# Merge blocks split into a gate part and a branch part around the RWKV-7 state waits of a hybrid decoder layer

## The edit

A merge block is cut into `merge_gate` and `merge_branch`. In the RWKV chain the gate stays where the block was and the branch goes behind the state increments; the output products that need no result of the correction solve go ahead of the wait for it. In the GDN chain each r/k/v block is cut after 3 of its 16 contraction steps; two blocks more go ahead of the chain, so none is left behind it, and merge blocks 0 and 1 take that place, around the transposes of the GDN output. Gates and branches of blocks 8 and 9 are laid between the products of the chunks with themselves. Before these stand now 3, 2 and 1 merge blocks in other places: the boundaries are moved as `U_EXPS`, `U_PREP` and `U_STORE` show. The weight loads and the gating on POOL follow the new order; blocks 0 and 1 get output places of their own.

```diff
@@ pe_gdn and its constants
-        RKV_EARLY, RKV_PREP = 2, 7
+        RKV_EARLY, RKV_PREP = 2, 9
         RKV_CHAIN = RKV_EARLY + 4 + RKV_PREP
+        def rkv_part(pe, j, k0, k1):
+            n, m = N_RKV + j, M_RKV + j
+            if k0 == 0:
+                weights(pe, n)
+                pe.wait_ge(pev, m - 1)
+            w = ring[:, n % 4, :].rearrange("p (k n) -> p k n", k=KT)
+            for k in range(k0, k1):
+                mm = pe.matmul(psum[m % 2][:, 0:T], w[:, k, :], HT[:, k, :], start=k == 0, stop=k == KT - 1)
+            if k1 == KT:
+                mm.then_inc(pdone, 1)
...
+                rkv_part(pe, RKV_CHAIN + c, 0, 3)
                 pe.wait_ge(k_r, c + 1)
...
-                rkv_block(pe, RKV_CHAIN + c)
+                rkv_part(pe, RKV_CHAIN + c, 3, KT)
             for j in range(RKV_CHAIN + NC, 24):
                 rkv_block(pe, j)
+            merge_block(pe, 0)
             pe.wait_ge(k_n, 3)
             for g in range(4):
+                if g == 2:
+                    merge_gate(pe, 1)
                 if g >= 2:
                     pe.wait_ge(k_yd, g - 1)
...
+            merge_branch(pe, 1)
@@ act_gdn: the LoRA activations (tanh, two sigmoids) come here from the head of act_rest,
@@ and merge_evac of blocks 0 and 1 follows the last r/k/v evacuation
@@ stage boundaries
-        U_SUMS, U_BONUS, U_EXPS, U_PREP, U_STORE, U_CHAIN = 3, 5, 7, 10, 17, 20
+        U_SUMS, U_BONUS, U_EXPS, U_PREP, U_STORE, U_CHAIN = 3, 5, 6, 8, 18, 20
@@ pe_rest, products of the chunks with themselves
                 mm.then_inc(r_a, 1)
-            for u in range(U_PREP, U_CHAIN):
+                if c % 2 and c < 8:
+                    (merge_branch if c % 4 == 3 else merge_gate)(pe, U_PREP + c // 4)
+            for u in range(U_PREP + 2, U_CHAIN):
                 merge_block(pe, u)
@@ pe_rest, chain
                     tokens(c + 1)
-                merge_block(pe, FILL[c])
+                merge_gate(pe, FILL[c])
                 pe.wait_ge(r_sr, c + 1)
...
                 mm.then_inc(r_sa, 1)
-                if FILL2[c] is not None:
-                    merge_block(pe, FILL2[c])
+                if c:
+                    ... (the products of XR with RS, and those of rows 64:96 with VV, moved up)
                 pe.wait_ge(r_ss, c + 1)
...
                 mm.then_inc(r_up, 1)
                 if c:
-                    ... (the products of XR with RS, of rows 64:96 with VV, of rows 0:32 with SK)
+                    out_products(slice(0, 32), lambda h, q: SK[quad(h), q, :]).then_inc(r_yp, 1)
+                merge_branch(pe, FILL[c])
+                if FILL2[c] is not None:
+                    merge_block(pe, FILL2[c])
@@ act_rest, chain
-                merge_evac(act, FILL[c])
+                gate_evac(act, FILL[c])
                 act.wait_ge(r_sa, c + 1)
...
+                branch_evac(act, FILL[c])
+                if FILL2[c] is not None:
+                    merge_evac(act, FILL2[c])
@@ v_rest, chain
                 v.wait_ge(r_up, c + 1)
-                if c:
-                    v.wait_ge(r_yp, c)
```

More of the change, by code:

```diff
@@ L137, in per_channel @@
     return out
-N_SMALL, N_QKV, N_QUP, N_KVUP, N_Z, N_RKV, N_LORA = 0, 15, 39, 47, 51, 59, 83
+N_SMALL, N_QKV, N_QUP, N_KVUP, N_Z, N_RKV, N_FIRST, N_LORA = 0, 15, 39, 47, 51, 59, 83, 86
 N_MERGE = 86
 N_OUT = N_MERGE + 72
-M_SMALL, M_QKV, M_QUP, M_KVUP, M_Z, M_RKV, M_LORA = 0, 15, 39, 55, 75, 83, 107
+M_SMALL, M_QKV, M_QUP, M_KVUP, M_Z, M_RKV, M_FIRST, M_LORA = 0, 15, 39, 55, 75, 83, 107, 111
 M_MERGE = 131
@@ L157, in uses_with @@
         return M_KVUP + 5 * (n - N_KVUP) + 5
+    if n < N_FIRST:
+        return M_Z + n - N_Z + 1
     if n < N_LORA:
-        return M_Z + n - N_Z + 1
-    if n < N_MERGE:
+        return M_FIRST + (1, 4, 3)[n - N_FIRST]
+    if n < N_LORA + 3:
         return M_LORA + (16 if n == N_LORA else 24)
@@ L585, in act_gdn @@
             act.activation(stats[:, 40:56], stats[:, 24:40], ACT.Sqrt, scale=1.0 / 128, bias=con_("eps")).then_inc(k_nr, 1)
+            act.wait_ge(s_lr, 1)
+            act.activation(LR[0:64, 0, PAD:TP], LR[0:64, 0, PAD:TP], ACT.Tanh)
+            act.activation(LR[:, 1, PAD:TP], LR[:, 1, PAD:TP], ACT.Sigmoid)
+            act.activation(LR[0:32, 2, PAD:TP], LR[0:32, 2, PAD:TP], ACT.Sigmoid)
+            act.drain().then_inc(r_lr, 1)
             for j in range(RKV_CHAIN + NC, 24):
                 rkv_evac(act, j)
+            for u in range(2):
+                merge_evac(act, u)
         def invert(v, A, U, tmp, z):
@@ L802, in sp_rest, with load_w, pair_loads @@
         def sp_rest(sp, load):
+            win = w_in.rearrange("(k p) n -> p k n", p=128)
+            def load_w(n, src, k, width):
+                load(n, src, ring[:, n % 4, :].rearrange("p (k n) -> p k n", k=k))
+            def pair_loads(n, turn, pair):
+                b = BRANCHES[turn]
+                wb = w_branch[b].rearrange("(k p) n -> p k n", p=128)
+                gate = IN0_GATE + D * b + 256 * pair
+                load_w(n, win[:, :, gate:gate + 128], 16, 128)
+                load_w(n + 1, wb[:, :, 256 * pair:256 * pair + 256], 8, 256)
+                load_w(n + 2, win[:, :, gate + 128:gate + 256], 16, 128)
+            pair_loads(N_FIRST, 0, 0)
             load(N_LORA, w2, ring[0:64, N_LORA % 4, 0:BR])
@@ L806, in sp_rest @@
             load(N_LORA + 2, g2[128:160], ring[0:32, (N_LORA + 2) % 4, 0:BR])
[L807 to L823, removed]
             def last_load(n, src):
@@ L837, in sp_rest @@
             for turn in range(2):
-                for s in range(2):
-                    merge_loads(turn, s)
+                for pair in range(8):
+                    if turn or pair:
+                        pair_loads(N_MERGE + 24 * turn + 3 * pair, turn, pair)
             wb = w_branch[BRANCHES[2]].rearrange("(k p) n -> p k n", p=128)
@@ L868, in pe_rest @@
                 m += 1
-            for u in range(U_SUMS):
+            for u in range(2, U_SUMS):
                 merge_block(pe, u)
@@ L939, in pe_rest, with out_products @@
                 mm.then_inc(r_sa, 1)
-                if FILL2[c] is not None:
-                    merge_block(pe, FILL2[c])
+                def out_products(rows, rhs_of):
+                    for h in HEADS:
+                        q, o = place_of(h), psum[2 + h % 2][quad(h), 64 * (h // 8):64 * (h // 8) + 64]
+                        mm = pe.matmul(o, AM4[quad(h), c, q, rows], rhs_of(h, q), start=False, stop=rows.start == 0,
+                                       tile_position=(32 * (h // 2 % 4), 32 * (h // 2 % 4)), skip_group_check=True)
+                    return mm
+                if c:
+                    if c > 1:
+                        pe.wait_ge(r_yo, c - 1)
+                    pe.wait_ge(r_tk, min(c + 2, NC))
+                    for h in range(RH):
+                        o = psum[2 + h % 2][quad(h), 64 * (h // 8):64 * (h // 8) + 64]
+                        pe.matmul(o, XR[half(h), 0, h // 2, t], RS[half(h), h // 2, :], start=h < 8, stop=False,
+                                  tile_position=(64 * (h % 2), 32 * (h // 2 % 4)), skip_group_check=True)
+                    out_products(slice(64, 96), lambda h, q: VV[quad(h), c % 2, q, :])
                 pe.wait_ge(r_ss, c + 1)
@@ L1045, in weights1, with merge_loads_at, merge_products, merge_gate @@
             eng.wait_ge(wld[n % 4], 16 * (n // 4 + 1) + (16 if n % 4 == N_LORA % 4 else 0))
-        def merge_block(pe, u):
[L1049 to L1059, removed]
+        def merge_loads_at(u):
+            return N_MERGE + 3 * (u // 2) if u >= 2 else N_FIRST
+        def merge_products(u):
+            return M_MERGE + 2 * u if u >= 2 else M_FIRST + 2 * u
+        def merge_gate(pe, u):
+            n = merge_loads_at(u) + 2 * (u % 2)
+            weights1(pe, n)
+            wg = ring[:, n % 4, :].rearrange("p (k n) -> p k n", k=KT)
+            dense(pe, merge_products(u), [(128, SEQ, wg[:, k, :], HT[:, k, META:T], k == 0, k == KT - 1) for k in range(KT)])
+        def merge_branch(pe, u):
+            n, j = merge_loads_at(u) + 1, u % 2
+            weights1(pe, n)
+            wb = ring[:, n % 4, :].rearrange("p (k n) -> p k n", k=8)
+            dense(pe, merge_products(u) + 1, [(128, SEQ, wb[:, k, 128 * j:128 * (j + 1)], Y[:, BRANCHES[u // 16], k, :], k == 0, k == 7)
+                                              for k in range(8)])
+        def merge_block(pe, u):
+            merge_gate(pe, u)
+            merge_branch(pe, u)
         def last_merge_block(pe, u):
@@ L1100, in merge_pair @@
         def merge_pair(u):
+            if u < 2:
+                return Y[:, 2, u, :], Y[:, 2, 2 + u, :]
             if u < 32:
@@ L1104, in merge_pair, with gate_evac, branch_evac, merge_evac @@
             return Y[:, 0, u % 2, :], Y[:, 0, 2 + u % 2, :]
-        def merge_evac(act, u):
-            m = M_MERGE + 2 * u
+        def gate_evac(act, u):
             if u >= 2:
```

(19 more changed lines are left out.)

## The computation

```python
p = rmsnorm(x) @ W_in                       # all mixers' inputs and the gates
y_A = gated_deltanet(...)                   # "GDN": chunked delta rule, 8 heads
y_B = mla(...)                              # latent attention
y_C = rwkv7_time_mix(...)                   # 16 heads of 64, state S per head:
#   S = S*w_t + (S a_t) b_t^T + v_t k_t^T ;  y_t = S r_t
merged = sum_i sigmoid(gate_i) * (y_i @ w_branch[i])      # gate: K=2048, branch: K=1024
x = x + merged @ w_out
x = x + hierarchical_moe(rmsnorm(x))        # 32 experts, top 2 of one group
```

## Baseline

| | |
|---|---|
| time, median of three | 2435.55 us |
| time of the profiled execution, its span | 2434.46 us, 2432.6 us |
| busy: PE, PE weight load, DVE, ACT, POOL | 1992.7, 1437.5, 873.3, 429.0, 162.0 us |
| PE busy and DMA share of the 16 engines, 600 to 700 us (GDN chain) | 89.11 of 100 us, 0.30 |
| the same, 1000 to 1100 us (RWKV chain) | 83.80 of 100 us, 0.33 |
| the same, 1500 to 1600 us (experts) | 70.69 of 100 us, 1.01 |
| granted PE clock, 710 to 720 us, 750 to 760 us, 770 to 780 us | 1.00, 0.50, 1.00 |
| granted PE clock, 870 to 880 us, 890 to 900 us, 910 to 920 us | 1.00, 0.50, 1.00 |
| PE waits ahead of the transposes of the RWKV output (L973) | 4.6 us |
| the chain that ended last, by engine | PE 51%, DMA 33%, DVE 7% |

### Profiler output for the unedited kernel

The page is one execution under the profiler, slowest core; times in us unless marked ns, Lnnn a source line. Parts: engine busy times, 40 slices in busy tenths (PEclk is TensorE's granted clock), DMA queues, the critical chain, the costliest instruction groups (busy, mean ns, idle before and its releaser), DMA issues.

```text
span 2432.6 us, 40940 instructions
## 1 busy us (share of the span) xinstructions
PE 1992.7 (82%) x17382; PEld 1437.5 (59%) x17382; DVE 873.3 (36%) x1373; ACT 429.0 (18%) x863; POOL 162.0 (7%) x170
## 2 busy tenths in 40 slices
PE   7999999998999989888899998666666666666665
PEld 5999866767776878776799994222222222222222
DVE  5565552175235439200354344222222222222222
ACT  2100012330212210111234342111111111111101
POOL 0000000001000010211146310000000000000000
PEclk9999999999997989998999999888888888888887
DMA  5555442235323445432366578999999999999997
GB/s 165 152 156 172 130 138 70 74 100 141 88 72 94 132 122 155 127 88 71 105 191 204 201 258 341 420 422 422 422 422 422 422 422 422 422 422 422 422 422 291
DMA packets 355874, 592.65 MB, mean 244 GB/s; under 512 B 16992, under 2 KB 302176, under 8 KB 305552
## 3 DMA queue, kind: packets, MB, share of 16 engines
q1 hardware_dynamic: 332688, 565.97, 62.7%
q10 hardware_dynamic: 21792, 21.48, 2.6%
q0 software_dynamic: 1280, 3.54, 0.7%
HBM read 587.10 MB, written 3.87 MB: 243 GB/s over the span
## 4 chain that ended last, share of the span: by engine, by line
PE 51%; DMA 33%; DVE 7%; DVEq 3%; issue 2%; SPq 1%; ACT 1%; POOL 1%; POOLq 0%; ACTq 0%
PE bank L1942 26%; DMA arena<-in_e_up 19%; DMA arena<-in_e_down 12%; PE bank L1964 9%; PE bank L1628 4%; PE bank L1022 4%; DVE arena L602 1%; SPq L1547 1%; DVE arena L599 1%; DVEq L600 1%; PE bank L1654 1%; DVEq L647 1%; DVE arena L596 1%; DMA arena<-in_w_in 1%; DVEq L603 1%
## 5 line engine op out<-in xcount | busy, mean ns | idle before, releaser
L1942 PE MATMUL bank<-arena 128*128 128x256 f32 (+3 forms) x2944 | 694.1, 397 | 1.5 <-issue 1.5
L1942 PEld LDWEIGHTS bank<-arena 128*128 128x128 f32 (+2 forms) x2944 | 565.7, 195 | 123.6 <-issue 26.8
L1628 PE MATMUL bank<-arena 128*32 128x256 f32 x4096 | 321.9, 483 | 222.5 <-DMA arena<-in_e_up 222.5
L1628 PEld LDWEIGHTS bank<-arena 128*32 128x32 f32 x4096 | 164.0, 138 | 402.3 <-issue 226.4
L1840 DVE TENSOR_TENSOR arena<-arena,bank 128x512 f32<-128x512 f32 x264 | 169.7, 684 | 578.7 <-PE bank L1605 566.0
L2083 ACT ACTIVATE arena<-bank 128x256 f32<-128x256 f32 (+5 forms) x211 | 81.7, 388 | 905.1 <-PE bank L1942 657.4
L1654 PE MATMUL bank<-arena 128*32 128x512 f32 x1024 | 128.7, 623 | 68.6 <-DMA arena<-in_e_down 55.1
L1964 PE MATMUL bank<-tokens_upper,weights_upper 128*128 128x272 f32 (+2 forms) x592 | 172.9, 292 | 3.8 <-DVEq L2197 3.4
L1964 PE MATMUL bank<-tokens_lower,weights_upper 128*128 128x272 f32 (+2 forms) x592 | 172.2, 291 | 0.0
L1964 PE MATMUL bank<-tokens_upper,weights_lower 128*128 128x272 f32 (+2 forms) x592 | 172.0, 290 | 0.0
L1942 PE MATMUL bank<-parts_at 128*128 128x256 f32 x1152 | 137.7, 283 | 4.3 <-issue 4.3
(11 more groups left out here) (367 smaller groups left out, 1659.0 us busy)
## 6 DMA issues: line engine op xcount, KB each, us to landing
arena<-in_e_gate SPq DMA_DIRECT2D x64, 2048.0 KB, 29.4
arena<-in_e_up SPq DMA_DIRECT2D x64, 2048.0 KB, 32.8
arena<-in_e_down SPq DMA_DIRECT2D x64, 2048.0 KB, 31.0
arena<-in_w_in SPq DMA_DIRECT2D x116, 1024.0 KB, 5.2
arena<-in_w_branch SPq DMA_DIRECT2D x24, 1024.0 KB, 5.3
arena<-in_w_out ACTq DMA_DIRECT2D x16, 1024.0 KB, 7.6
arena<-in_w_q_up SPq DMA_DIRECT2D x8, 576.0 KB, 3.9
arena<-in_w_kv_up SPq DMA_DIRECT2D x4, 1024.0 KB, 4.9
```

The source lines that it names most:

```text
L1628: mm = pe.matmul(psum[2][32 * q:32 * q + 32, 0:256], XGT[:, b, jj, 32 * m:32 * m + 32], w[:, :, k, 128 * q:128 * q + 128], start=h == 0 an ...
L1942: mm = pe.matmul(psum[m % 2][0:rows, 0:cols], lhs, rhs, start=first, stop=last)
```

## Measured

New time over old: 0.9769, so faster.

The kernel after takes 2377.73 us, the median of four runs (2376.88 to 2383.43), against 2435.19 us before (median of four); the ratio is 0.9769 with a 95% interval of 0.9752 to 0.9786, that is 57.5 us less. The profiled execution of after is the slowest of its four (2383.43 us, span 2381.6 us), so the two traces stand only 51.0 us apart.

The account below looks back on a forecast made before the run. TensorE was taken to set the pace from about 600 to 1240 us, the DMA-bound expert stage behind moving with it; 19 + 13 + 7 + 12 + 8 + 6 - 5 = 60 us gave 2375 us, range 2352 to 2402.

Parts of the forecast that it names:

- seven terms of the sum: Whole changed stretch, about 600 to 1240 us: 19 + 13 + 7 + 12 + 8 + 6 - 5 = 60 us.
- the 12 us of clock behind the GDN norm: After the thin stretch there the clock falls to 0.50, costing 17 us; merge blocks in that stretch return some 12 us.
- 19 us for the waits: RWKV chain: branch and moved output products outlast the 1.9 us state wait and 0.5 us solve wait; 19 us go.
- 6 us for the clock in the filling blocks: RWKV chain: nine filling blocks take up to 12.87 us against 10.63, some 12 us, of which half may return.
- The GDN chain: Three of sixteen steps cover the 0.8 us waits, 6.6 us; two extra blocks cover the 6.1 us inverse wait; 13 us.
- The GDN norm and the last transposes: Merge blocks cover some 3 us of short norm waits; the branch covers most of 4.6 us before last transposes; 7 us.
- The self products: Chunks' self products idle 8.5 us and fall to half clock; merge pieces between them should give 8 us of both.
- The price, 5 us for the preparation on VectorE: Four merge blocks fewer between LoRA and self products: VectorE's preparation becomes as long as TensorE's work; 5 us taken off.
- The strongest case against the forecast: Preparation and exponentials, with 42 us less merge work, idle TensorE tens of us at half clock; near 2445 us; slower 0.03.

## Afterwards

### Why the prediction was right, and where it was not

The prediction was 2375 us, within 2352 to 2402; the kernel takes 2377.73 us, 57.5 us less than before, where the sum said 60. That the total came so close is in part luck. Of the seven terms of the sum one failed outright, the 12 us of clock behind the GDN norm, and four others were off in size or in place. By stages of the two profiled executions, which stand 51 us apart, the GDN chain with its norm gave 16.3 us (16 forecast), the stage of the low-rank products and the preparation none (7 forecast), the self products 12.8 us (8 forecast), and the RWKV chain to the last transposes 27.4 us (29 forecast), less 5.2 us for a longer wait at its start that was not foreseen.

**The main cause is the RWKV chain.** TensorE waited in each of eight chunks 1.9 us for the state update on VectorE and 0.5 us for the solve's copy on ScalarE. The branch (3.7 us) behind the state increments, and output products ahead of the wait for the solve, cover both. With the chain alone put back the kernel took 2408.86 us, 31.1 us more, which is over half of the 57.5 us (28.7 us within the chain by the traces), and both waits returned with 14.8 and 4.0 us. With only the output products put back it took 2389.03 us: the branch carries about 20 of the 31 us by the medians, and 24.1 of the 28.7 us by the traces. The forecast had 19 us for the waits and 6 us for the clock in the filling blocks. The waits are right; the clock's part was looked for in the wrong products. The nine filling blocks took 106.6 us before and about 103 us after, but 103.6 us with the chain put back too, so what they gained is not the chain's. Slower in the waiting kernel were the small products behind the wait: the token transposes took up to 1.54 us in place of 0.87 in all seven chunks that have them behind a wait, and the first products of a chunk 1.07 in place of 0.65 in three, together about 6 us. Idle time for which no wait is shown changed less: 9.3 us within the chain put back, 7.2 us in that of after.

The granted clock of 10 us windows was 0.83 to 0.84 in seven of the fifteen between 1000 and 1150 us with the chain put back, and 0.66 in one more; in the kernel after it was below 1.00 in three, each at or behind idle time of 1.8 or 3.4 us for which no wait is shown (a third idle time, of 2.0 us, left it at 1.00). From 1000 to 1020 us, with the same small products and no idle time, it was 1.00. So the small products of this chain do not bring the clock down by themselves; it fell only behind idle time. The Trainium skill, "TensorE: Matmul & The Clock Gate", section "HAM oscillation — how this bites in real kernels", describes a kernel in which idle time between bursts of products, there for DMA, brings the clock down again ahead of each burst. This trace agrees in the pattern, with idle times of 1.9 us for VectorE and of up to 1.9 us more for no wait that is shown.

**The GDN chain gave what was forecast, 13 us.** Three contraction steps of the next block ahead of the 0.8 us wait: with the blocks in one piece the kernel took 7.9 us more, and the wait returned with 8.3 us in nine chunks (forecast 6.6). The cut into two pieces gains 0.69 us of each 0.82. Two blocks more ahead of the chain cover the wait for its stored inverse: with seven in place of nine it took 6.4 us more, and the 6.1 us returned. In its trace the kernel with the blocks in one piece comes to the RWKV chain 6.8 us later than the kernel after, but leaves it 1.1 us earlier; a part of that is the wait described under the self products, which was 3.1 us shorter there.

**The GDN norm and the last transposes: half right, 7 us forecast.** The short waits at the norm (about 3 us) are gone. The wait ahead of the last transposes is not: 4.6 us before, 4.3 us after. More work was indeed laid ahead of it, 24.4 us of products in place of 10.6. But the root that the RWKV norm needs is taken by ScalarE in program order. Before it stand now the evacuations of the branch and of the first of two whole blocks (until 1147.8 us), then two copies of 3.7 us together, then a copy of weights whose load is issued only at 1147.83 us, in the midst of that work:

```profile
1155.62 1.91 ACT L1132 ACTIVATE parts_at<-arena 128x2048 fp32r<-128x2048 f32 x1 [4.21 <-DMA arena<-in_w_in]
1157.55 1.28 ACT L1267 ACT_TABLE_LOAD   x1
1158.84 0.32 ACT L1267 ACTIVATE arena<-arena 128x32 f32<-128x32 f32 x1
```

VectorE had its sums at 1144.6 us and stood idle 14.6 us for the root; before the change it was the root that waited for VectorE, 1.5 us. The root came 25.4 us after the last output copies of the chain (1158.84 against 1133.44 us in the trace), where it had come after 11.6 us before the change (1209.46 against 1197.91 us). The step that failed is the assumption that work on TensorE covers a wait without holding back what ends it.

**The clock behind the GDN norm: forecast 12 us, measured next to none.** The granted clock is 0.50, that is 1.2 GHz, from 739 to 769 us after, as it was from 732 to 766 us before, 4 us less of it, and the stage as a whole gained 0.0 us. The step that failed was the cause: the thin stretch of transposes ahead was blamed. TensorE is busy without a gap from 705 to 735 us in the kernel after, at 1.00, and the clock falls all the same during the low-rank products of 64 rows that follow. With a product of 128 rows behind each of them the clock stayed at 1.00 to the end of them, and fell in the next low-rank products (128 rows, then 32), though TensorE had no gap. In both kernels, before and after, it comes back only when the full products of a merge block run behind them. So the low-rank products bring it down. In the first kind TensorE also pauses between products for the evacuations, 0.09 us in most microseconds; whether that has a part in the first fall, the runs do not tell. In the second kind it did not pause, and ScalarE stood idle 0.9 us ahead of each evacuation, so there the pace of the evacuations is not the cause.

**The self products: forecast 8 us, measured 10 us, but not kept in full.** These are the products of each chunk with itself. Pieces of merge blocks between them took the idle time from 8.5 to 0.6 us and the clock stayed at 1.00. With the pieces taken out the first transposes of the chain came 10.2 us later. Not foreseen was what follows: the inverse of the RWKV products, on VectorE and through two stores and loads, takes about 107 to 111 us from the last mask, and the ten blocks that hide it now take 103.9 us in place of 106.5, at full clock. TensorE waits for it 7.5 us in the profiled execution, 3.6 to 6.5 us in the profiled executions of five other kernels that keep the pieces, 2.3 us (for ScalarE behind the same store) before. So a part of the gain of the self products ends in this wait. Of the 10.2 us, 1.6 were left at the second token transposes of the chain against the trace of the kernel after, and 5.9 and 6.5 against two traces of kernels that are the same up to there; by the medians it is 7.8 us.

**The price, 5 us for the preparation on VectorE, was 0.9 us.** Four merge blocks fewer between the low-rank products and the self products hide it, and TensorE waits 0.9 us for its end; the forecast that both become equally long was right. The strongest case against the forecast, tens of us of idle time there and an end near 2445 us, did not come about.

**The end moved with the chain.** Behind the last transposes the two traces differ by nothing (51.3 us by stages, 51.0 us by spans), though the expert stage is bound by DMA: its loads start with TensorE's progress.

What stays open: the time of runs of one kernel differs by up to 17 us here (2383.35 to 2400.44 us), so parts of a few microseconds are read better from the traces than from the medians, and the profiled execution of the kernel after is itself 5.7 us above its median. Most of that may be the wait for the stored inverse: two other kernels, the same up to there, reach the first products of the RWKV chain at 977.95 and 978.50 us, this trace at 982.84 us. Its faster executions were not profiled. What the idle time is for which no wait is shown, up to 3.4 us at a time in the chain of the kernel after, stays open too.

### What to carry to other kernels

When a chain of engines leaves TensorE idle, cut the independent work at the places of the waits, and put a piece longer than the wait behind the instruction that starts it; a whole block at one place of the chunk covers one wait and leaves the others. In this chain the small products behind a wait ran at the lower clock (about 6 us over the chain, beside 18.8 us of waits), so taking the wait out gave back more than its own length.

Before work is moved over a wait, look at what the waited-for engine does for that work: an evacuation or a load that goes into its queue ahead of the needed instruction moves the wait along. And look for what was hidden behind the stretch that gets shorter, here the inverse: it becomes the next wait. Compare two traces between common points before and behind such a wait, since it varies from execution to execution (3.6 to 7.5 us here) and takes up or adds to what was changed ahead of it.

### What the runs showed of the hardware

TensorE's granted clock fell from 1.00 to 0.50 while the engine was busy in all records: in the kernel with sixteen products of 128 rows laid between the first low-rank products it was busy 30.00 of 30.00 us from 740 to 770 us, and the clock fell between 762 and 763 us, in low-rank products of 128 and then 32 rows. Without the added products it fell at 738 to 739 us already, in the products of 64 rows, with 0.91 us or more of each microsecond busy. The added products cost more than they gained (the stage got 2.1 us longer).

One product more in each step of the LoRA stage, far ahead of the expert stage and with no data in common, came with 29.6 us of idle time "issue" at one line of the expert loop, five times up to 6.3 us, which no other trace of this study has. The queue that loads instructions moved 46 packets (0.75 MB) in that stage, where it moved 3 to 5 in every other trace, and two of them lie within each of the five idle times. This points to TensorE waiting there for its instructions. That the added products moved the loop to another place among the loaded blocks of instructions is a likely reason, which no run tested. This is one execution, the slowest of its kernel (2400.44 us).
